# SSM decay by one 46-row matmul per chunk with the exponential in place in PSUM, three banks for the projections, and the samples' steps a slot later

## What was changed

Four things change:

- The cumulative sum is computed once in the first stage, split into three bfloat16 parts (`cpt`), turned by TensorE (`ct`), copied by ScalarE (`cst`), and stored to DRAM (`cumd`). For each unit SyncE loads rows of it into the tiles LH and RH. `seg` is one matmul of 46 rows by 512 columns: 12 rows give one side of the difference, 3 rows the other, 31 rows a coarse mask by blocks of four tokens.
- ScalarE takes one exponential of 128x512 in place in the PSUM bank. VectorE reads the bank itself: `min(E, 1) * cbm`. The next use of the bank waits for that product.
- The projections rotate through three banks (0, 1, 2) rather than two.
- The samples' steps move to bank 3, which they share with the chunk's state product, and TensorE runs each one slot later, behind the first projection of that slot.

```diff
     def pp_bank(*key):
-        return pp_at[key] % 2
+        return pp_at[key] % 3
     def pp_free(*key):
         n = pp_at[key]
-        if n < 2:
+        if n < 3:
             return act_done["gt", 39]
-        prev, by = pp[n - 2]
+        prev, by = pp[n - 3]
         return by[("ev",) + prev]
...
+    def step_of(n, s):
+        n, s = (n, s - 1) if s else (n - 1, 7)
+        if 0 <= n < 32 and (n % 4, s) in STEP_AT:
+            return (n // 4, *STEP_AT[n % 4, s])
+    def bank3_free(*key):
+        n = bank3_at[key]
+        return (bank3[n - 1][1], bank3[n - 1][2]) if n else (dve_done, ("vt", 33))
...
+            def ct(r):
+                if r == 0:
+                    e.wait_ge(*dve_done["cpt"])
+                    e.wait_ge(*act_done["ec"])
+                else:
+                    e.wait_ge(*act_done["cst", 0])
+                for p in ((0, 1), (2,))[r]:
+                    for b in range(4):
+                        a = 512 * (p % 2) + 128 * b
+                        ins = e.transpose(psb(7)[:, a:a + 128], cpt[:, p, 128 * b:128 * b + 128], identb)
+                ins.then_inc(*pe_done.up("ct", r))
...
             def seg(u, c):
-                if 4 * u + c >= 2:
-                    e.wait_ge(*act_done["E", 4 * u + c - 2])
-                e.matmul(v3(ps[5 + c % 2], 4), lhsT=identb, rhs=negm.unsqueeze(1).broadcast_to([128, 4, 128]), start=True, stop=False)
-                for h in range(4):
-                    col = slice(4 * g + h, 4 * g + h + 1)
-                    for t in (dth, dtl):
-                        ins = e.matmul(ps[5 + c % 2][:, h * 128:(h + 1) * 128], lhsT=t[:, 4 * s + c, col].broadcast_to([128, 128]), rhs=trib,
-                                       start=False, stop=(h == 3 and t is dtl))
+                n = 4 * u + c
+                if n >= 2:
+                    e.wait_ge(*dve_done["MT", n - 2])
+                if c == 0:
+                    e.wait_ge(*row_in[u % 2][u])
+                r = rows46(u)
+                e.matmul(ps[5 + c % 2], lhsT=LH[r, 128 * c:128 * c + 128], rhs=RH[r, 512 * c:512 * c + 512], start=True, stop=True).then_inc(
+                    *pe_done.up("seg", n))
             def back(u, c):
...
-                if n:
-                    e.wait_ge(*dve_done["H", n - 1])
+                by, what = bank3_free("pst", n, 0)
+                e.wait_ge(*by[what])
...
                     if n + 1 < 32:
-                        for k, j in PP_SLOTS[s]:
+                        item(PP_SLOTS[s][0][0], n + 1, PP_SLOTS[s][0][1])
+                    st = step_of(n, s)
+                    if st:
+                        step(*st)
+                    if n + 1 < 32:
+                        for k, j in PP_SLOTS[s][1:]:
                             item(k, n + 1, j)
...
-                    if 0 <= n < 32 and (n % 4, s) in STEP_AT:
-                        step(n // 4, *STEP_AT[n % 4, s])
...
             def decay(u, c):
-                for h in range(4):
-                    ins = e.activation(out=Et[c % 2][:, h, :], in_=ps[5 + c % 2][:, h * 128:(h + 1) * 128], func=AF.Exp,
-                                       bias=ncum[:, 4 * s + c, 4 * g + h:4 * g + h + 1])
-                ins.then_inc(*act_done.up("E", n))
+                e.activation(out=ps[5 + c % 2], in_=ps[5 + c % 2], func=AF.Exp).then_inc(*act_done.up("E", n))
...
-                e.tensor_tensor(out=MT[c % 2], in0=Et[c % 2], in1=cbm[:, c:c + 1, :].broadcast_to([128, 4, 128]), op=ALU.mult).then_inc(
-                    *dve_done.up("MT", n))
+                e.scalar_tensor_tensor(out=MT[c % 2], in0=v3(ps[5 + c % 2], 4), scalar=1.0, in1=cbm[:, c:c + 1, :].broadcast_to([128, 4, 128]),
+                                       op0=ALU.min, op1=ALU.mult).then_inc(*dve_done.up("MT", n))
...
+            def load_rows(u):
+                if u >= 2:
+                    e.wait_ge(*pe_done["seg", 4 * (u - 2) + 3])
+                a = 64 * (u % 2)
+                for p in range(3):
+                    e.dma_start(out=v3(LH[a + 4 * p:a + 4 * p + 4, :], 4), in_=cumd[p, u].rearrange("(c h) q -> h c q", c=4)).then_inc(
+                        *row_in[u % 2].up(u))
+                e.dma_start(out=RH[a + 12:a + 15, :], in_=cumd[:, u].rearrange("p r q -> p (r q)")).then_inc(*row_in[u % 2].up(u))
```

More of the change, by code:

```diff
@@ L102, in build_pass @@
     kf = din("kf", [128, K_N])
-    kb = din("kb", [128, 1408])
+    kb = din("kb", [128, 1540])
     w_dt = din("w_dt", [128, 8, 32])
@@ L129, in build_pass @@
     ynd = nc.dram_tensor("ynd", [128, 16, SEQ], BF16, kind="Internal").ap()
+    cumd = nc.dram_tensor("cumd", [3, 32, 16, 128], BF16, kind="Internal").ap()
     ud = nc.dram_tensor("ud", [2, 4, 32, 82, 128], BF16, kind="Internal").ap()
@@ L148, in build_pass @@
     KF = sb("KF", [128, K_N], F32, r0)
-    KB = sb("KB", [128, 1408], BF16, r0)
+    KB = sb("KB", [128, 1540], BF16, r0)
     identb, trib, bmk = KB[:, 0:128], KB[:, 128:256], s16(KB[:, 256:1280])
-    negm = KB[:, 1280:1408]
+    rh0, lh0, hind = KB[:, 1280:1408], KB[:, 1408:1536], KB[:, 1536:1540]
     dth = sb("dth", [128, 16, 32], BF16, r0)
@@ L198, in build_pass @@
     usp = sb("usp", [128, 512], F32, pa1)
-    dtav = sb("dtav", [128, 16, 32], F32, list(pa1))
+    pa3 = list(pa1)
+    dtav = sb("dtav", [128, 16, 32], F32, pa3)
+    cpt = sb("cpt", [128, 3, 512], BF16, pa3)
+    cst = sb("cst", [128, 3, 4, 128], BF16, pa3)
     xn = sb("xn", [128, 4, 1024], BF16, pa1)
@@ L203, in build_pass @@
     xns = sb("xns", [64, 1024], BF16, pa1)
-    assert pa1[0] <= x0 + 164 * 512
+    assert pa1[0] <= x0 + 164 * 512 and pa3[0] <= pa1[0]
     U4 = sb("U4", [128, 82, 128], BF16, [v0])
@@ L226, in build_pass @@
     cbm = sb("cbm", [128, 4, 128], F32, pb)
-    Et = [sb("Et%d" % i, [128, 4, 128], F32, pb) for i in range(2)]
+    RH = sb("RH", [128, 2048], BF16, pb)
+    LH = sb("LH", [128, 512], BF16, pb)
     MT = [sb("MT%d" % i, [128, 4, 128], BF16, pb) for i in range(2)]
@@ L287, in build_pass @@
     h0f_in, h0T_in, hs_out, yn_out = ring("h0f_in", 2), ring("h0T_in", 2), ring("hs_out", 2), ring("yn_out", 2)
+    cum_out, row_in = tally("cum_out", 16), ring("row_in", 2)
     ht_out, raw_out = ring("ht_out", 2), tally("raw_out", 16)
@@ L291, in build_pass, with rows46 @@
     xo_in, y_out = ring("xo_in", 4), ring("y_out", 4)
+    def rows46(u):
+        return slice(64 * (u % 2), 64 * (u % 2) + 46)
     SRC = {"wg": w_wg, "c1": w_c1, "c2": w_c2, "wo": w_wo}
@@ L371, in build_pass, with bank3_table @@
                (3, 4): ("S", 6), (3, 6): ("S", 7)}
[L373 to L383, removed]
+    def step_of(n, s):
+        n, s = (n, s - 1) if s else (n - 1, 7)
+        if 0 <= n < 32 and (n % 4, s) in STEP_AT:
+            return (n // 4, *STEP_AT[n % 4, s])
+    def bank3_table():
+        out = []
+        for n in range(33):
+            for s in range(8):
+                st = step_of(n, s)
+                if st:
+                    g, k, i = st
+                    by, what = {"f": (act_done, ("zs_s", g)), "c": (act_done, ("xact_s", g)), "x": (dve_done, ("Bt_s", g)),
+                                "b2": (act_done, ("cdc", g)), "b1": (dve_done, ("cb_s", g)), "y1": (dve_done, ("yacc", g)),
+                                "Y": (dve_done, ("ya", g, i)), "S": (dve_done, ("S", g, i)), "yt": (dve_done, ("t1_s", g)),
+                                "ms": (act_done, ("rsl", g))}[k]
+                    out.append(((k, g, i), by, what))
+                if n < 32 and s % 2 == 1:
+                    out.append((("pst", 4 * n + s // 2, 0), dve_done, ("H", 4 * n + s // 2)))
+        return out
+    bank3 = bank3_table()
+    bank3_at = {key: n for n, (key, _, _) in enumerate(bank3)}
+    def bank3_free(*key):
+        n = bank3_at[key]
+        return (bank3[n - 1][1], bank3[n - 1][2]) if n else (dve_done, ("vt", 33))
     def bch(t, u, c, width):
@@ L560, in _ @@
                     cums()
+                elif kind == "ct":
+                    ct(n)
                 elif kind == "tp":
@@ L658, in step @@
                 w = v3(wtile("wg", g), 8)
-                by, what = step_free(g, k, i)
+                by, what = bank3_free(k, g, i)
                 e.wait_ge(*by[what])
@@ L663, in step @@
                         for kc in range(8):
-                            ins = e.matmul(ps[2][:, q * 64:(q + 1) * 64], lhsT=w[:, kc, q * 128:(q + 1) * 128], rhs=hT[:, kc, SEQ:NT],
+                            ins = e.matmul(ps[3][:, q * 64:(q + 1) * 64], lhsT=w[:, kc, q * 128:(q + 1) * 128], rhs=hT[:, kc, SEQ:NT],
                                            start=(kc == 0), stop=(kc == 7))
@@ L669, in step @@
                         for tap in range(4):
-                            ins = e.matmul(s16(ps[2][:, j * 64:(j + 1) * 64]), lhsT=Dg[:, j, tap, :], rhs=xps[:, j, :, tap:tap + 4],
+                            ins = e.matmul(s16(ps[3][:, j * 64:(j + 1) * 64]), lhsT=Dg[:, j, tap, :], rhs=xps[:, j, :, tap:tap + 4],
```

(62 more changed lines are left out.)

37 lines of the change are left out of this document (16 added, 21 removed).

## The program it belongs to

```python
dtc = dt.reshape(bsz, c, q, g, r)
cum = jnp.cumsum(dtc * a, axis=2)                      # within a chunk of q = 128 tokens
seg = cum[:, :, :, None] - cum[:, :, None]
decay = jnp.exp(jnp.where(mask, seg, -jnp.inf))        # mask: lower triangle
cb = jnp.einsum('bcqgn,bckgn->bcqkg', cc, bc)
y_intra = jnp.einsum('bcqkgr,bckgrp->bcqgrp', cb[..., None] * decay, xdt)
st = jnp.einsum('bcqgn,bcqgrp->bcgrpn', bc, xdt * decay_end[..., None])
h_next = chunk_decay * h_prev + st                     # a serial scan over the 16 chunks
y = (y_intra + y_inter) + ssm_d * xs
```

## The kernel as it stood

| | |
|---|---|
| median of 3 runs | 1766.88 us |
| the profiled execution's own time | 1764.15 us |
| its span on the slowest core | 1762.6 us |
| TensorE matmul busy | 1436.9 us, 82% |
| VectorE busy | 876.9 us, 50% |
| ScalarE busy | 824.8 us, 47% |
| GpSimd busy | 580.7 us, 33% |
| 880 to 1120 us: PE, DVE, ACT, POOL busy of 240 us | 205.31, 153.61, 153.34, 116.38 |
| 880 to 1120 us: granted TensorE clock | 0.96 |
| ScalarE copy PSUM to SBUF 128x512 (L916) | 618 ns |

### One profiled run, no edit

How to read it: one execution, slowest core, us unless ns; L and a number is a source line. 1 busy time by engine, 2 the same in 40 slices (tenths; PEclk the granted TensorE clock), 3 DMA queues, 4 the chain that set the end, 5 groups by cost and what they waited for, 6 DMA issues and landing times.

```text
span 1762.6 us, 31435 instructions; the slowest of 8 cores (1750.1 to 1762.6 us)
## 1 busy us (share of the span) xinstructions
PE 1436.9 (82%) x9616; PEld 742.4 (42%) x9616; DVE 876.9 (50%) x1539; ACT 824.8 (47%) x1842; POOL 580.7 (33%) x589
## 2 busy tenths in 40 slices
PE   3756978686897987879888888789785999999976
PEld 1322444444553444444444444344342444444432
DVE  1232257666367566665766657666676111111135
ACT  0323342545766766666656666566564111111133
POOL 1000131500245354453645535454354000222235
PEclk8887999996799999999999999999997999999988
DMA  9565524311104225142251332513222622222246
GB/s 248 161 118 143 137 49 103 87 37 37 38 12 114 61 62 117 24 102 73 53 124 25 94 82 50 112 35 79 78 49 75 222 37 48 67 37 37 42 136 234
DMA packets 121834, 151.57 MB, mean 86 GB/s; under 512 B 25774, under 2 KB 101806, under 8 KB 117546
## 3 DMA queue, kind: packets, MB, share of 16 engines
q1 hardware_dynamic: 108714, 103.52, 18.7%
q0 software_dynamic: 12960, 46.04, 15.8%
HBM read 154.90 MB, written 43.56 MB: 113 GB/s over the span
## 4 chain that ended last, share of the span: by engine, by line
PE 57%; ACT 12%; issue 11%; DVE 10%; DMA 5%; POOL 2%; DVEq 0%; SPq 0%; ACTq 0%; POOLq 0%
PE ps L587 11%; PE ps L752 10%; PE ps L754 6%; PE ps L454 6%; PE ps L583 4%; DMA wa<-w_ada 4%; PE ps L784 3%; ACT Et L935 3%; DVE yg L1276 2%; PE ps L411 2%; PE ps L510 2%; ACT L935 2%; PE ps L620 2%; ACT sil L852 2%; ACT sq L955 1%
## 5 line engine op out<-in xcount | busy, mean ns | idle before, releaser
L587 PE MATMUL ps<-hT,rb 128*128 128x512 bf16 x1536 | 377.3, 391 | 23.6 <-DVE cb_s L1306 15.6
L587 PEld LDWEIGHTS ps<-hT,rb 128*128 128x128 bf16 x1536 | 142.7, 100 | 184.0 <-issue 52.4
L1251 DVE TENSOR_TENSOR MT<-Et,cbm 128x512 bf16<-128x512 f32 x128 | 165.5, 1298 | 81.6 <-ACT Et L935 77.0
L935 ACT ACTIVATE Et<-ps,dt_all 128x128 f32<-128x128 f32 x512 | 146.1, 375 | 38.9 <-DVE MT L1251 23.6
L1050 ACT ACTIVATE sgc<-ps 128x512 f32<-128x512 f32 (+1 forms) x80 | 40.9, 522 | 257.8 <-PE ps L754 257.0
L583 PE MATMUL ps<-xpad,Dg 128*128 128x512 bf16 x512 | 126.2, 386 | 23.8 <-ACT xact L921 18.7
L1510 POOL TENSOR_TENSOR Hd<-HT,dt_all 128x256 f32<-128x256 f32 x128 | 83.9, 655 | 160.6 <-DVE HT L1263 153.9
L454 PE MATMUL ps<-wv,hT 128*128 128x512 bf16 (+1 forms) x544 | 128.4, 398 | 2.4 <-DVE ust L1118 2.4
L1259 DVE TENSOR_TENSOR ytmp<-ps,dt_all 128x256 f32<-128x256 f32 x128 | 54.0, 422 | 150.2 <-PE ps L638 142.0
L754 PE MATMUL ps<-hT,rb 128*128 128x512 bf16 (+1 forms) x640 | 128.1, 343 | 0.0
L1611 POOL TENSOR_TENSOR xdtd<-xdt,dt_all 128x1024 bf16<-128x1024 bf16 x32 | 60.8, 1900 | 195.2 <-DVE xdt L1379 195.2
(11 more groups left out here) (242 smaller groups left out, 2807.0 us busy)
## 6 DMA issues: line engine op xcount, KB each, us to landing
h0f<-st_h SPq DMA_DIRECT2D x64, 256.0 KB, 3.4
o_hs<-h0f SPq DMA_DIRECT2D x64, 256.0 KB, 2.8
wa<-w_ada SPq DMA_DIRECT2D x12, 1024.0 KB, 11.8
rb<-w_wg POOLq DMA_DIRECT2D x8, 1536.0 KB, 10.9
xt<-xp SPq DMA_DIRECT2D x16, 512.0 KB, 12.4
h0T<-st_hT POOLq DMA_DIRECT2D x32, 256.0 KB, 4.3
ynd<-ynst SPq DMA_DIRECT2D x32, 256.0 KB, 2.1
yn<-ynd SPq DMA_DIRECT2D x4, 2048.0 KB, 19.9
```

The lines of the kernel that those rows point to most:

```text
L587: ins = e.matmul(bank, lhsT=w[:, kc, c0_:c0_ + 128], rhs=hT[:, kc, blk(s)], start=(kc == 0), stop=(kc == 7))
L935: ins = e.activation(out=Et[c % 2][:, h, :], in_=ps[5 + c % 2][:, h * 128:(h + 1) * 128], func=AF.Exp, bias=ncum[:, 4 * s + c, 4 * g + h:4 ...
L1251: e.tensor_tensor(out=MT[c % 2], in0=Et[c % 2], in1=cbm[:, c:c + 1, :].broadcast_to([128, 4, 128]), op=ALU.mult).then_inc(*dve_done.up("MT ...
```

## Timing with the edit

Run time stayed within half a per cent, down by 0.31%.

The changed kernel takes 1760.89 us (median of 9 runs) against 1766.96 us for the kernel before on the same chip. The ratio is 0.9969, 95% interval 0.9957 to 0.9981: 6 us faster, where 91 us were forecast. Times in this document are medians of all runs, ratios are taken from the fast runs alone (in a slow run the cores of one die show a lower clock), so two kernels are compared by their ratios where the two differ. The profiled execution has a span of 1757.7 us on its slowest core (1762.6 before), which in both kernels is core 7.

The account below looks back on a forecast made before the run. TensorE's fixed order was taken to set the pace, busy some 85% of the time in the 32 units. Sum: 1767 - 58 - 25 - 20 + 4 + 8 = 1676 us, range 1635 to 1720 us.

Parts of the forecast that it names:

- One matmul for nine: At `seg` on TensorE: one 512-column matmul adds 0.22 us instead of 0.67 us, saving 58 us over 128 chunks.
- MT shorter by 74 us of VectorE: VectorE's product MT, reading PSUM, takes about 0.73 us instead of 1.31 us; 25 us of the saving on the path.
- Third bank and later steps: Before projections and convolution on TensorE: part of 22.5 and 19.5 us idle time goes, saving 20 us.
- New waits: On TensorE: `seg` waits for MT, with a table load at unit start, and bank 3 is shared; costs 8 us.
- the rival that gave 1772 us: Per unit, the MT chain to third `seg` and bank 3's queue hold TensorE 3 us longer, 96 us; chance 0.08.
- First stage: In the first stage, before the units: the added splits and transposes cost about 4 us.

Follow-up runs that it names:

- the exponents' part alone: Changed kernel with projections back on two banks and sample steps back in bank 2 at their old place: 1748.67 us, 0.9915 of the kernel before.

## Looking back

### Why the prediction was wrong

I forecast 1676 us, faster; the kernel took 1760.89 us. The direction was right and the size was not. The main cause of the small gain is that TensorE's waits did not shrink. It had 54 us fewer columns to run, but it follows a fixed order of handovers with VectorE and ScalarE, and new waits of 50.9 us (the exponents' matmul `seg` for VectorE's product MT, 9.6 us for the exponential before) and 38 us (the chunk's state product for PSUM bank 3) took the place of old ones. TensorE's idle time in the scan was 129 us before and 127 us after, where the forecast had it fall by 37 us. What shows it in part: putting 24 of VectorE's sample steps behind MT in its own list, and nothing else, took the changed kernel from 0.9969 to 0.9829 of the kernel before (1734.29 us), 25 of the 85 us that were missed.

Against the forecast the 85 us divide, by an estimate from the two traces, into 36 us of waits that did not go, 24 us of work at the low clock, 19 us between matmuls that do not wait, 4 us of columns and 2 us in the first stage.

- **One matmul for nine, 58 us straight off the path.** Right in the columns: 54.4 us of them went. Mis-sized in the stream: I counted 0.22 us for the one matmul, but a projection starts 0.32 us after it, and where it has 128-row matmuls on both sides it costs 0.10 us more again on entry. It has 46 rows and its neighbours 128, and each such change costs about 0.10 us at full clock, 14.6 us in all at `seg`. With the samples' steps, whose matmuls have 64 rows, put between projections too, changes of this kind cost 27.5 us against 14.4 us before.
- **MT shorter by 74 us of VectorE, 25 us of it on the path.** MT became as short as forecast, but by itself that brought nothing on the path. MT fell from 1298 to 683 ns over its 128 instances, 79 us. All MT of the two kernels (ns shortest/median/longest), before and after:

```profile
L1251 DVE TENSOR_TENSOR MT<-Et,cbm x128: 673/1054/5054, 482.5 to 1352.0; 128x512 bf16<-128x512 f32 x128
```

```profile
L1304 DVE SCALAR_TENSOR_TENSOR MT<-ps,cbm x128: 670/683/693, 487.9 to 1343.9; 128x512 bf16<-128x512 f32 x128
```

  I took the stretch of 6 us in which TensorE stood behind the 4.70 us MT for MT's own. It belongs in large part to the meeting of VectorE with a run of GpSimd operations, Dg (the convolution's diagonal matrices) and h0f. With MT out of the way, VectorE's product ynst, which reads two SBUF tensors, ran into the same operations: with the exponents' part alone its longest instance rose from 2216 to 4314 ns, and TensorE's wait before the samples' mean-square matmul was 46.6 us against 45.5 us before. With that part alone and Dg cut to 2 of 128 columns the wait was 23.4 us and the time 2.1% less. In the whole change the wait is 15.2 us; that took the short MT and the later steps together.

  The Trainium skill, page SBUF — State Buffer, section "Who interferes with whom", says that a VectorE instruction with two SBUF inputs contends with a GpSimd instruction that reads SBUF, and that one with at most one SBUF input outside the fast modes does not. The trace agrees on the operands: MT with one operand in PSUM stays within 670 to 693 ns. How long the VectorE operation loses is seen in the traces alone: ynst, which started at 890.65 us in a run of four Dg and two h0f (888.25 to 894.34 us, about 1 us each), ended only when the whole run was over: 4.31 us for the first instance, 5.33 us for the two.
- **Third bank and later steps, 20 us gained.** Wrong, in sign: that part alone took 1772.13 us against 1764.15 us. The idle time before the projections did go (22.5 us, whole) and before the convolution by half (19.5 to 9.6 us). But it was bought by putting the samples' steps and the chunk's state product into one bank, which cost 38 us before the state product and 11 us before another sample step (y1), and by running TensorE's steps a slot later than VectorE's list has them. The third bank and the shared bank with the steps at their old place took 0.992 of the kernel before, against 0.9915 without them: nothing gained.
- **New waits, 8 us.** The failed step with the largest error. I named the right chain (table load 1.28 us, exponential, MT, third `seg`) and the queue for bank 3, counted both at a quarter of a microsecond per unit in the sum, and at 3 us per unit in the rival that gave 1772 us. They were 50.9 us and 38 us in 32 units, 2.8 us a unit, against 9.6 us in all before: close to the rival, to whose outcomes I had given a chance of 0.08. In 24 units the step in VectorE's list lengthens the first. That VectorE's list had not been moved was known beforehand, and I did not follow it through one unit.
- **First stage, 4 us.** It was 6 us: the first `seg` comes 6.2 us later. Before it TensorE waits 4.6 us for GpSimd (0.5 us before), which first fills LH and RH (0.60 and 4.02 us).
- **The clock.** Not in the sum at all. The mean granted clock of the scan fell from 0.97 to 0.95, and the work done at 1.2 GHz added 44.7 us rather than 21.0 us. After a stall of 1.96 us at 896 us, eight projection matmuls took 3.17 us and not 1.90. Before, 45.5 us of the waits lay in eight stretches of up to 6 us; after, 50.9 us lie in 32 of up to 2.8 us, and between the first and the last `seg` the clock falls 25 times and not 11 times. The sum of the waits does not set it: 129 us of idle time went with 21.0 us added, 127 us with 44.7 us, and 183 us, with a third bank for `seg`, with 34.3 us. With VectorE's list moved it was 27.0 us, with the exponents' part alone and Dg cut 8.1 us. So the same idle time cost more after the change, presumably because of how it lies; which stalls lower the clock was not tested by itself.

What stays open: what makes the other half of the wait before the samples' mean-square matmul, and how much of the 38 us at bank 3 would come off the time if steps and state product had banks of their own while the projections keep three. All eight banks are taken, and this was not tried.

### What to carry to other kernels

- Where engines follow fixed lists, moving one engine's instruction a slot later without moving its reader in the other list makes the reader a stopper for all that stands behind it; follow one unit through all lists before counting a gain. Here that order alone was worth 25 us of 1761.
- A wait seen behind one slow instruction need not go with it. Ask what made it slow, and which instruction will meet the same neighbour next.
- A saving in matmul columns comes out whole only if TensorE does not stand still afterwards: new stalls of one to two microseconds cost their own length, and here one of 1.96 us was followed by a stretch at half clock.
- Columns are not all that a matmul holds of the stream. Read from start times what one of the new shape takes among its neighbours (here 0.32 us for 0.21 us of columns).

### What the runs showed of the hardware

- ScalarE takes the exponential of 128x512 float32 from a PSUM bank into the same bank in 582 ns in the mean, against 595 ns for a copy of that size from PSUM to SBUF in the same kernel.
- A VectorE operation on two SBUF tensors that meets a back-to-back run of GpSimd operations can wait for the run, not for one of them: 4.70 us for one MT (0.68 us with the bank as operand), 5.33 us for two ynst (median 1.06 us each). With Dg cut to 2 of 128 columns no ynst took over 1.54 us.
- A matmul of 46 or 64 rows followed by one of 128 rows, or the other way round, costs 0.10 us beyond its columns at full clock (273 places in the changed kernel, 27.5 us); two of the same kind cost 4 to 8 ns.
- Giving `seg` a third PSUM bank, taken from the projections, removed its whole wait of 50.9 us and made the kernel 2.7% slower (1804.73 against 1760.89 us): the projections and the convolution then waited 59.6 us for yg and 37.7 us for xact.
